# Expert rows stored without their norm, a ninth weight buffer used earlier, and the returned rows loaded behind the last weights

### What does this kernel compute?

```python
x = x + diff_attention(rms_norm(x, attn_norm_g[1]), k_sh, v_sh, ...)
h = rms_norm(x, ffn_norm_g[1])       # x * rsqrt(mean(x * x)) * g
logits = h @ w_router
top_vals, top_idx = lax.top_k(logits, 2)
top_w = jax.nn.softmax(top_vals, axis=-1)
for e in range(8):                   # gate and up 1024 x 3584, down 3584 x 1024, for each expert
    out = out + ((silu(h @ w_gate[e]) * (h @ w_up[e])) @ w_down[e]) * gates[:, e:e + 1]
x = x + out
return rms_norm(x, final_norm_g)
```

### Which lines change?

The rows are stored as they are (x itself), without gain and norm factor. The gain is applied per 128 columns when a gathered or fetched row set is copied out of PSUM; the norm factor reaches fetched rows through the sums that already carry each slot's token number. The copy with the gain and its four VectorE products are gone, so buffer 8 (which shares memory with the attention's arrays) is free after the last logits. `ring_first` and the order of the first loads are new, the first short item's gate and up come after the second long step, and the read-back of the returned rows goes from GpSimd's queue to SyncE's, behind the last weights and in two parts. Cut to its core:

```diff
-        parts(1)
-        short_hidden("first", 0)
-        parts(3, ("first", "long_gate", 0), ("first", "long_up", 0))
+        parts(4, ("first", "long_gate", 0), ("first", "long_up", 0))
         open_hidden("first", 1, U1, T1)
         parts(4)
         long_turn("first", 0)
         parts(4, ("first", "long_gate", 1), ("first", "long_up", 1))
+        short_hidden("first", 0)
...
-        h_dram = nc.dram_tensor("h_dram", (SEQ, DW), F32).ap()
+        x_rows = nc.dram_tensor("x_rows", (SEQ, D), F32).ap()
...
-        ring_first = [0, 1, 2, 3, 4, 7, 0, 5, 6, 1, 7, 0, 8, 2, 3, 4, 5, 6, 1, 2, 7, 0, 8, 3, 4, 2, 5, 6, 1, 7, 0, 2, 3, 4, 5,
-                      6, 2, 1, 7, 0, 3, 4, 1, 5, 6, 2, 7, 0, 3]
+        ring_first = [0, 1, 2, 3, 4, 0, 1, 8, 5, 6, 2, 3, 0, 7, 1, 4, 8, 5, 6, 2, 3, 0, 7, 1, 4, 8, 5, 6, 2, 3, 0, 7, 1, 4,
+                      5, 6, 2, 3, 0, 7, 1, 4, 5, 6, 2, 3, 0, 7, 1]
...
-                if v == 1:
+                r = ring_first[v]
+                if r == 1:
                     sp.wait_ge(sem["pe_done"], w.pe("kvq", 3, 1))
-                elif v <= 4:
-                    sp.wait_ge(sem["lo_ready"], n_dense - RAW_SLOTS + 2 * (v - 1))
-                elif v == FIRST_BLOCKS:
+                elif r <= 4:
+                    sp.wait_ge(sem["lo_ready"], n_dense - RAW_SLOTS + 2 * (r - 1))
+                elif r == 5:
                     sp.wait_ge(sem["pe_done"], w.pe("o_turn", 1, 0))
-                elif ring_first[v] == FIRST_RAW - 1:
-                    sp.wait_ge(sem["pe_done"], w.pe("short_gather"))
-                    sp.wait_ge(sem["rows_out"], 16)
+                elif r == 8:
+                    sp.wait_ge(sem["pe_done"], w.pe("logits", PAIRS - 1, 0))
                 else:
                     sp.wait_ge(sem["pe_done"], order.unit_done[n_dense - 1])
...
-                    done = 3 if base == 0 and n == 2 else 0
+                    done = {2: 3, 3: 1}.get(n, 0) if base == 0 else 0
...
-            for v in range(1, 5):
+            early = FIRST + step_blocks(2) + step_blocks(3)
+            for v in (1, 2, 3, 7, 8, 4, 9, 13):
                 first_free(v)
-                load(v, FIRST[v][0], None, *FIRST[v][2:], False)
-            for half in range(2):
-                first_free(FIRST_BLOCKS + half)
-                load(FIRST_BLOCKS + half, "gu", None, 2, half, False)
-            sp.wait_ge(sem["h_rows"], 2 * TILES + 1)
-            sp.dma_start(h_dram.rearrange("(t p) d -> p t d", p=P), h_rows).then_inc(sem["rows_out"], 16)
-            first_free(5)
+                kind, _, s, half = early[v]
+                load(v, kind, None, s, half, False)
+            sp.wait_ge(sem["x_sum"], 32)
+            sp.dma_start(x_rows.rearrange("(t p) d -> p t d", p=P), x[:, :, :]).then_inc(sem["rows_out"], 16)
             sp.wait_ge(sem["ranked"], 1)
             short_first = sp.value_load(expert_ids[0:1, 3 * EXPERT_PAIRS:3 * EXPERT_PAIRS + 1], min_val=0, max_val=N_EXPERTS - 1)
             for v in range(5, FIRST_BLOCKS):
-                if v > 5:
-                    user_before(v)
+                user_before(v)
                 load(v, FIRST[v][0], short_first, *FIRST[v][2:], False)
-            user_before(FIRST_BLOCKS + 2)
-            load(FIRST_BLOCKS + 2, "down", None, 1, 0, False)
             load_pair(0)
...
+            sp.wait_ge(sem["y_done"], w.at("y_done", 16 * 4))
+            for t in range(TILES):
+                sp.dma_start(y_back[:, t, :, :].rearrange("p k d -> p (k d)"), y_dram[(1 + 2 * t) * P:(3 + 2 * t) * P, :].rearrange("(p k) d -> p (k d)", k=2)
+                             ).then_inc(sem["y_in"][t], 16)
+            sp.wait_ge(sem["pe_done"], w.pe("last", "short_gu", 2, 0))
+            sp.dma_start(final_gain[:, :], ins["final_norm_g"].rearrange("(o d) -> o d", o=1).to_broadcast([P, D])).then_inc(sem["gain_in"], 16)
...
-                pool.wait_ge(sem["token_ready"], w.at("token_ready", 2))
+                pool.wait_ge(sem["token_ready"], w.at("token_ready", 3))
                 pool.sem_inc(sem["fetch_asked"], 1)
-                nc.gpsimd.memset(area(0, 2, DW)[:, :, BLK:BLK + 1], 0.0).then_inc(sem["rows_cleared"], 1)
-                pool.wait_ge(sem["rows_cleared"], w.at("rows_cleared", 1))
-                pool.sem_inc(sem["fetch_asked"], 1)
-                pool.indirect_dma_start(e_in[0], None, h_dram[:, :], bass.IndirectOffsetOnAxis(ap=token_at[:, 0:1], axis=0),
+                pool.indirect_dma_start(e_in[0], None, x_rows[:, :], bass.IndirectOffsetOnAxis(ap=token_at[:, 0:1], axis=0),
                                         bounds_check=SEQ - 1, oob_is_err=False
                                         ).then_inc(sem["long_rows_in"], 16)
-                pool.indirect_dma_start(e_in[1], None, h_dram_halves, bass.IndirectOffsetOnAxis(ap=token_at[:, 1:2], axis=0),
+                pool.indirect_dma_start(e_in[1], None, x_halves, bass.IndirectOffsetOnAxis(ap=token_at[:, 1:2], axis=0),
                                         bounds_check=2 * SEQ - 1, oob_is_err=False
                                         ).then_inc(sem["short_rows_in"], 16)
                 pool.wait_ge(sem["long_rows_in"], w.at("long_rows_in", 16))
                 pool.sem_inc(sem["scale_asked"], 1)
-                nc.gpsimd.tensor_scalar(halves_of(e_in[0]), halves_of(e_in[0]), e_in[0][:, BLK:BLK + 1], None, ALU.mult).then_inc(sem["long_norm"], 1)
+                nc.gpsimd.tensor_scalar(e_in[0], e_in[0], e_norm[:, 0:1], None, ALU.mult).then_inc(sem["long_norm"], 1)
                 pool.wait_ge(sem["short_rows_in"], w.at("short_rows_in", 16))
                 pool.sem_inc(sem["scale_asked"], 1)
-                nc.gpsimd.tensor_scalar(e_in[1][:, 0:BLK], e_in[1][:, 0:BLK], e_in[1][:, BLK:BLK + 1], None, ALU.mult
-                                        ).then_inc(sem["short_norm"], 1)
+                nc.gpsimd.tensor_scalar(e_in[1], e_in[1], e_norm[:, 1:2], None, ALU.mult).then_inc(sem["short_norm"], 1)
...
-            pool.wait_ge(sem["y_done"], w.at("y_done", 16 * 4))
-            v = FIRST_BLOCKS + END_DOWN + 5
-            pool.wait_ge(sem["pe_done"], w.pe("last", "short_gu", 2, 0))
-            pool.wait_ge(sem["two_in"][w.ring(v)], w.block_in(v))
-            pool.sem_inc(sem["back_asked"], 1)
-            pool.dma_start(y_back.rearrange("p t k d -> p t (k d)"),
-                           y_dram[P:, :].rearrange("(t p k) d -> p t (k d)", t=TILES, k=2)).then_inc(sem["y_in"], 16)
-            load_gain(1)
...
             def long_rows(key, g):
-                act.wait_ge(sem["pe_done"], w.pe(*key, g))
-                nc.scalar.copy(xe_hi[:, g * BLK:(g + 1) * BLK], bank((*key, g))).then_inc(sem["long_hi"], 1)
-
-            def short_rows(key):
-                act.wait_ge(sem["pe_done"], w.pe(*key))
-                nc.scalar.copy(xe_short.rearrange("p (h m) n -> p h m n", h=2), bank(key).rearrange("p (m h n) -> p h m n", h=2, n=SHORT)
-                               ).then_inc(sem["short_rows"], 1)
+                for m in range(4):
+                    k = 4 * g + m
+                    act.wait_ge(sem["pe_done"], w.pe(*key, g))
+                    nc.scalar.activation(xe_hi[:, k * P:(k + 1) * P], bank((*key, g))[:, m * P:(m + 1) * P], ACT.Copy,
+                                         scale=gain_col(4, k)).then_inc(sem["long_hi"], 1)
...
-            def rows_times_gain(half, tiles=range(TILES)):
-                cols = slice(half * BLK, (half + 1) * BLK)
-                dve.wait_ge(sem["gain_in"][0], 16)
-                for t in tiles:
-                    dve.wait_ge(sem["x_sum"], 28 + 2 * half + t + 1)
-                    nc.vector.tensor_tensor(h_halves[:, 2 * t + half, 0:BLK], x[:, t, cols], gains[:, 0, cols], ALU.mult
-                                            ).then_inc(sem["h_rows"], 1)
...
-            nc.vector.tensor_copy(h_rows.rearrange("p t (c n) -> p t c n", c=2)[:, :, :, BLK:HALF_W],
-                                  rstd("ffn1", 0, TILES).rearrange("p (t c n) -> p t c n", c=1, n=1).to_broadcast([P, TILES, 2, HALF_W - BLK])
-                                  ).then_inc(sem["h_rows"], 1)
...
+                    nc.vector.reduce_sum(e_norm, slot_sums[:, :, 4:6], axis=AX_X).then_inc(sem["token_ready"], 1)
...
-                dve.wait_ge(sem["long_hi"], w.at("long_hi", n + g + 1))
-                part = (slice(None), slice(g * BLK, (g + 1) * BLK))
-                nc.vector.tensor_tensor(xe_lo[part], bank((*key, g)), as_f32(xe_hi[part]), ALU.subtract).then_inc(sem["long_lo"], 1)
+                dve.wait_ge(sem["long_hi"], w.at("long_hi", n + 4 * g + 4))
+                for m in range(4):
+                    k = 4 * g + m
+                    part = (slice(None), slice(k * P, (k + 1) * P))
+                    nc.vector.scalar_tensor_tensor(xe_lo[part], bank((*key, g))[:, m * P:(m + 1) * P], gain_col(4, k), as_f32(xe_hi[part]),
+                                                   ALU.mult, ALU.subtract).then_inc(sem["long_lo"], 1)
+
```

(119 more changed lines are left out.)

### What does the profiler show before the change?

How to read it: one execution, slowest core, us unless ns; L and a number is a source line. 1 busy time by engine, 2 the same in 40 slices (tenths; PEclk the granted TensorE clock), 3 DMA queues, 4 the chain that set the end, 5 groups by cost and what they waited for, 6 DMA issues and landing times.

```text
span 1354.7 us, 16935 instructions
## 1 busy us (share of the span) xinstructions
PE 1322.9 (98%) x6353; PEld 943.6 (70%) x6353; DVE 791.0 (58%) x916; ACT 661.8 (49%) x823; POOL 49.6 (4%) x50
## 2 busy tenths in 40 slices
PE   9999999999999999999999999999999999999996
PEld 8888788888888877765566665666655666666562
DVE  6555446555569667866456555566445565544463
ACT  5444344444455664754455554455444455444451
POOL 1000001000000010000010000100000200000000
PEclk9999999999999999999999999999999999999999
DMA  9745456555455619999999999999999999999995
GB/s 382 305 156 187 155 173 234 188 187 189 151 187 187 242 33 370 428 413 427 421 401 427 430 426 427 425 427 428 428 428 427 426 427 426 429 428 428 426 427 233
DMA packets 40432, 451.71 MB, mean 333 GB/s; under 512 B 4826, under 2 KB 4954, under 8 KB 8352
## 3 DMA queue, kind: packets, MB, share of 16 engines
q1 hardware_dynamic: 37680, 441.91, 80.0%
q0 software_dynamic: 2528, 8.63, 1.6%
q10 hardware_dynamic: 144, 0.09, 0.0%
HBM read 445.60 MB, written 6.59 MB: 334 GB/s over the span
## 4 chain that ended last, share of the span: by engine, by line
PE 79%; DMA 16%; DVE 3%; ACT 1%; issue 1%; POOL 0%; SPq 0%; DVEq 0%; ACTq 0%; POOLq 0%
PE psum L2042 19%; PE psum L2043 18%; PE psum L2044 18%; PE psum L2431 15%; DMA raw<-in_moe_w_gu 8%; DMA raw_more<-in_moe_w_gu 4%; DMA raw_first<-in_moe_w_gu 2%; PE psum L2088 1%; PE psum L2089 1%; PE psum L2090 1%; DMA work<-y_dram 1%; PE psum L2098 1%; DVE w_lo L1452 1%; ACT w_hi L1084 1%; PE psum L2469 1%
## 5 line engine op out<-in xcount | busy, mean ns | idle before, releaser
L1452 DVE TENSOR_TENSOR w_lo<-raw,w_hi 128x1024 fp32r<-128x1024 f32 (+1 forms) x150 | 265.3, 1779 | 213.0 <-ACT w_hi L1084 211.9
L1084 ACT CAST w_hi<-raw 128x1024 fp32r<-128x1024 f32 (+1 forms) x150 | 223.5, 1498 | 216.3 <-PE psum L2044 160.8
L2044 PE MATMUL psum<-w_hi,actA_lo 128*128 128x512 f32 (+1 forms) x752 | 291.2, 387 | 0.0
L2042 PE MATMUL psum<-w_hi,actA_hi 128*128 128x512 f32 (+1 forms) x644 | 256.3, 398 | 14.8 <-DVE w_lo L1452 13.5
L2043 PE MATMUL psum<-w_lo,actA_hi 128*128 128x512 f32 (+1 forms) x644 | 248.3, 386 | 0.0
L2042 PEld LDWEIGHTS psum<-w_hi,actA_hi 128*128 128x128 f32 x644 | 121.4, 189 | 59.4 <-DVE w_lo L1452 20.3
L2044 PEld LDWEIGHTS psum<-w_hi,actA_lo 128*128 128x128 f32 x752 | 141.7, 188 | 29.6
L2431 PE MATMUL psum<-raw_more,const 128*64 128x512 f32 x608 | 137.4, 595 | 0.0
L2043 PEld LDWEIGHTS psum<-w_lo,actA_hi 128*128 128x128 f32 x644 | 121.7, 189 | 21.8
L1452 DVE TENSOR_TENSOR w_lo<-raw_more,w_hi 128x1024 fp32r<-128x1024 f32 x54 | 65.2, 1227 | 98.2 <-ACT w_hi L1084 96.7
L2042 PE MATMUL psum<-w_hi,actB_hi 128*128 128x512 f32 x292 | 114.6, 393 | 0.0
(11 more groups left out here) (283 smaller groups left out, 1952.2 us busy)
## 6 DMA issues: line engine op xcount, KB each, us to landing
raw_more<-in_moe_w_gu SPq DMA_DIRECT2D x45, 2048.0 KB, 25.5
raw<-in_moe_w_gu SPq DMA_DIRECT2D x38, 2048.0 KB, 24.8
raw_more<-in_moe_w_down SPq DMA_DIRECT2D x20, 2048.0 KB, 25.2
raw<-in_moe_w_down SPq DMA_DIRECT2D x19, 2048.0 KB, 25.3
work<-in_moe_w_gu SPq DMA_DIRECT2D x15, 2048.0 KB, 19.5
raw_first<-in_moe_w_gu SPq DMA_DIRECT2D x14, 2048.0 KB, 25.5
raw<-in_ret_w_in SPq DMA_DIRECT2D x22, 1024.0 KB, 9.6
work<-in_moe_w_down SPq DMA_DIRECT2D x8, 2048.0 KB, 27.9
```

The lines of the kernel that those rows point to most:

```text
L1084: nc.scalar.copy(hi_of(u)[:, 0:size], raw_of(w, u)[:, 0:size]).then_inc(sem["hi_ready"], 1)
L1452: nc.vector.tensor_tensor(lo_of(u)[:, 0:size], raw_of(w, u)[:, 0:size], as_f32(hi_of(u)[:, 0:size]), ALU.subtract).then_inc(sem["lo_ready" ...
L2042: nc.tensor.matmul(dst, l_hi[:, k, cols], r_hi[:, kk, rcols], start=first, stop=False)
L2044: return nc.tensor.matmul(dst, l_lo[:, k, cols], r_hi[:, kk, rcols], start=False, stop=last)
```

### What were the times without the change?

| what | value |
|---|---|
| time, median of 3 runs | 1358.29 us (1357.83 to 1359.2) |
| the profiled execution: its time / its span | 1356.58 us / 1354.7 us |
| busy PE / PEld / DVE / ACT / POOL | 1322.9 / 943.6 / 791.0 / 661.8 / 49.6 us |
| moved by DMA | 451.71 MB, mean 333 GB/s |
| chain that ended last | PE 79%, DMA 16%, DVE 3%, ACT 1% |

### What was expected?

The prediction took weight loading by DMA to bound the expert part. From 1358.3 us it took 2.5 us for the end and 0.3 us, giving 1355.5 us; it forecast 1355.3 us, between 1351.0 and 1357.8 us.

### Did it help?

The kernel needs nearly the same time, 0.44% more.

The changed kernel took 1364.26 us (median of 6 runs, 1361.84 to 1366.03), the kernel before 1358.06 us beside it. The ratio is 1.0044, with a 95% interval of 1.0034 to 1.0053: about 6 us slower. The profiled execution after took 1362.28 us, with a span of 1359.9 us against 1354.7 us.

The account below looks back on a forecast made before the run.

Parts of the forecast that it names:

- DMA sets the end; a block is 4.9 us: Expert part: weights bound the kernel, DMA full at 427 GB/s from 900 us on; a 2 MB block takes 4.9 us.
- One block goes into the hole after the last logits: Hole at 480 to 500 us: one block loads there, another before ranking ends; alone 4.9 us or more head start.
- The buffers give it all back: Soon after the hole, at 560 to 600 us: buffers, not bandwidth, hold loads, so most of the head start is lost.
- The 0.8 us put on one later buffer: Nineteenth block of that stretch: its new buffer comes free at about 586.4 instead of 585.7 us, 0.8 us later.
- "PE itself can't start much sooner", net 0 to +0.5 us in the middle: Middle, near 586 us: PE idles under half a us, so it gains little; net 0 to +0.5 us.
- The slower way that I named: End: returned rows land near 1346 us and the ring costs 0.8 us, about 1361 us; chance of slower 0.06.
- The end gains 2.5 us: Kernel's end: with weights loaded before returned rows, final sums start near 1343.1 and not 1345.6 us, 2.5 us sooner.

Follow-up runs that it names:

- the new end alone: Kernel before with only the returned rows' read-back, in two parts, and the final gain's load moved to SyncE's queue behind the last weights: 1354.78 us.

### Why was the prediction wrong?

It said 1355.3 us and faster at 0.55; the kernel took 1364.3 us, about 6 us more than before. The main cause is that TensorE lost its filler beside VectorE's routing chain, the forty small operations on gates and tables of items. The change moved the first short item's gate and up, seven microseconds of TensorE on weights that need no split, behind the second long step. Nothing was left to run while VectorE spent 538.8 to 545.7 us on routing, so TensorE stood for 5.53 us and then issued its products at half the rate (granted clock 0.78 and 0.88 in the stretches of 540 to 550 and 550 to 560 us) for another 2.5 us: the twelve products from 546.97 to 552.26 us took 5.3 us, and twelve at 0.23 us take 2.8. With only the routing chain moved behind the splits that TensorE needs next, to where TensorE has the short item's gate and up to run, the changed kernel took 1356.85 us, 7.4 us less.

What that run shows is the price of the chain ahead of the tenth part's split in the new order. That it was the moved item that laid the chain bare is read from the two traces: VectorE splits the tenth part at 545.64 us before and at 545.70 us after, and only TensorE's order differs. Putting the short item back did not undo the loss by itself: with the new buffers kept the kernel took 1366.28 us, as TensorE then waited 3.05 us for the short rows, whose copy the change had moved to VectorE, and the load queue stood for 22 us. With the old buffers and loads as well it took 1362.46 us, and with that copy also moved ahead of the ninth part's split 1357.06 us.

Point by point:

- **DMA sets the end; a block is 4.9 us.** This held. DMA is full in both kernels from 720 us on, and the 2.93 MB fewer that the changed kernel had loaded by then are 6.9 us.
- **One block goes into the hole after the last logits.** This held. The changed kernel had loaded 2.4 MB more by 530 us, 5.6 us of DMA.
- **The buffers give it all back.** In direction this held, but the loads did not only lose their lead: they fell 4.0 MB behind by 600 us. The queue asked for nothing from 533.85 to 550.03 us. With the routing chain moved it still asked for nothing from 537.38 to 547.63 us, and that kernel had 1.14 MB less by 720 us than the kernel before. What the new buffers are worth without the stall stays open. The changed kernel with the routing chain moved took 1.1 us less than the kernel before, and the one with short item and buffers as before and the short rows copied early 0.2 us less; but these two also differ in the order of the short item, and their intervals leave anything from nothing to some 4 us. The 0.8 us put on one later buffer could not be seen, as the changed kernel was behind by then.
- **"PE itself can't start much sooner", net 0 to +0.5 us in the middle. This step failed.** That TensorE idles there for under half a microsecond is true of the kernel before (0.4 us), and it bounds only what TensorE can gain. The sum had no term for TensorE coming later, as if moving seven microseconds of its work cost nothing; the runs show 7.4 us in that place. The diff's move of the short item and the VectorE chain lie in the same stretch, and I never set them side by side. The slower way that I named (returned rows late at the end) was not what happened. The sum also took 0.3 us off for the middle where the text has 0 to +0.5, and the forecast lies 0.2 us below the sum; both are small beside the 9 us missed.
- **Unscaled rows were left out of the sum.** That was a second miss. With the short item and the buffers as before and the short rows copied early, the kernel took 1357.06 us, and with the new end alone 1354.78 us: 2.3 us apart, and 3.0 us with each set against the kernel before beside it (-0.2 and -3.2 us). The intervals leave some 2 us either way. By 720 us the first had loaded 0.78 MB less, which is 1.8 us of DMA. A wait of 0.84 us for a weight's rest is one part seen; the remainder was not traced to a single wait. The copy of the short rows on VectorE causes no wait ahead of the split of the ninth part; behind it, with the short item early and the old buffers, it cost 5.4 us by the medians (4.7 with each set against its kernel before).
- **The end gains 2.5 us.** In direction this held. The new end alone made the kernel 3.2 us faster by the medians, 2.3 by the ratio (1.0 to 3.8), and its last short product to the final sums took 5.7 us and not 7.8. In the changed kernel it took 6.2 us, a gain of 1.6: the adds were to start as soon as VectorE was free, but the returned rows landed 1.1 us later.

Set in a row, the kernels differ by -3.2 us (the new end alone), +3.0 (unscaled rows), -0.9 (new buffers and the later short item, no stall) and +7.4 (the stall). That this makes 6.3 us, beside 6.2 measured, checks nothing, since each term is the difference of two neighbours in the row. It shows how the sizes compare, and each term carries the intervals of its two kernels.

The Trainium skill, page "Perfetto Trace Analysis", section "Optimization Strategies", advises to optimize the engines that block the critical path when the matmul engine idles. The trace agrees: moving 7 us of VectorE's work out of the way gave 7.4 us.

### What carries over to other kernels?

Work that needs nothing from the engine that prepares operands is a filler: before moving it, lay the helper engine's timeline beside it and ask what the main engine has left to run there. In a ring of buffers served by one queue in program order, the list of buffers and the order of use are one decision: the new list cost 8.3 us with the short item early, and with it late, the stall aside, the kernel was as fast as the one before. Where buffers bind, a head start of loads is soon gone. The bytes moved by the time DMA is full for good (here 440 to 720 us, at 427 GB/s), with the gain at the end (1.6 to 2.1 us), give the span of every kernel here within 2 us.

### What did the hardware show that was not expected?

The stall cost more than its length. After 5.53 us without a product, products of 128x512 started every 0.43 us, and 0.23 us apart again from 552.60 us on; these are the levels of 1.2 and 2.4 GHz. The Trainium skill, page "TensorE: Matmul & The Clock Gate", section "Wait — 56ns, not 53.3ns?", gives 426.7 ns at the lower level, which the trace shows (0.43), and 215.7 ns at the higher one, where the trace has 0.23 us, which is the figure to use here.

Such a stretch also came without a stall. In the profiled execution with the routing chain moved, the granted clock was low while PE was busy for all of the 20 us:

```profile
510.00:520.00 10.00, 10.00 (x57) 8.92 (x55) 3.41 (x17) 5.84 (x12) 0.18 (x1) 0.75 0.50 174
520.00:530.00 10.00, 10.00 (x54) 9.34 (x54) 6.29 (x24) 4.29 (x11) 0.52 (x1) 0.73 0.96 366
```

It took about 3.5 us: the first product on the third part of the first block came at 531.24 and not at 527.71 us, as it did after the change. In every other profiled execution the same work ran there at 1.00. Small products of 8 columns precede it in all of them, so what brought it on stays open.
